# A two-layer streaming encoder step: roots of the latents and queries move from GpSimd to ScalarE and VectorE, and work at the start is reordered

### What does this kernel compute?

```python
def rmsnorm(x, g):
    y = xf * lax.rsqrt(jnp.mean(xf * xf, axis=-1, keepdims=True) + EPS)
    return (y * g).astype(x.dtype)

def ada_modulation(c, w, b):
    m = jax.nn.silu(c) @ w + b
    return jnp.split(m, 6, axis=-1)

def mla_project(h, pos, p):          # h: modulated norm of x
    a = h @ w_in                     # D_MODEL 1024 -> 384 + 256 + 64
    cq, ckv, kr = jnp.split(a, [Q_LORA_RANK, Q_LORA_RANK + KV_LORA_RANK], axis=-1)
    cq, ckv = rmsnorm(cq, g_qa), rmsnorm(ckv, g_kva)
    q = (cq @ w_q_up).reshape(B, T, N_HEADS, QK_NOPE_DIM + QK_ROPE_DIM)
    qn = rmsnorm(q[..., :QK_NOPE_DIM], g_qn)
    qr = rope(rmsnorm(q[..., QK_NOPE_DIM:], g_qr), pos)
    kr = rope(rmsnorm(kr, g_kr), pos)
    return qn, qr, ckv, kr

def mla_keys(ckv, w_uk, g_kn):       # cached latents (1024 per stream) and new ones
    return rmsnorm(jnp.einsum('bkl,lhd->bkhd', ckv, w_uk), g_kn)
```

### What does the change do?

- Latent and query roots: the inverse root (GpSimd: add, then power -0.5) becomes a square root on ScalarE and a reciprocal on VectorE. GpSimd keeps the key roots and the rotations.
- Key units 6 and 7 are cut into parts and placed between the last weight pieces.
- The first transfers: `w_uk`'s first half goes in two transfers; the first keys go out on ScalarE's queue, and ScalarE waits for them before it issues its small transfers.
- Query transposes come ahead of the latent ones of the same tile, on TensorE and ScalarE.
- VectorE: key sum 6 comes earlier, the third late sum ahead of the third latent norm. In the key stage the modulation's transposes come behind the key products.

```diff
# SyncE
-            sp.dma_start(w_uk[:, :, 0:512], io["w_uk"][:, :, 0:512]).then_inc(w_uk_in[0], 16)
-            sp.dma_start(cacheT_0[:, :, 0:2 * P], io["cacheT"][:, :, 0:2 * P]).then_inc(cacheT_0_in[0], 16)
-            sp.dma_start(w_uk[:, :, 512:], io["w_uk"][:, :, 512:]).then_inc(w_uk_in[1], 16)
+            for k in range(LT):
+                sp.dma_start(w_uk[:, k, 0:512], io["w_uk"][:, k, 0:512]).then_inc(w_uk_in[k], 16)
+            sp.dma_start(w_uk[:, :, 512:], io["w_uk"][:, :, 512:]).then_inc(w_uk_in[2], 16)
...
# GpSimd
-            for i in range(len(LAT) + 1):
-                if i < len(LAT):
-                    r, n = (COLS + TS if i == 1 else P), lat_slots(i)
-                    pool.wait_ge(lat_ss, i + 1)
-                    inverse_root(rs_lat[0:r, i, 0:n], ss_lat[0:r, i, 0:n], [r, n]).then_inc(lat_rs, 1)
-                    lat_rope(i)
-                if i in Q_PROJECT:
-                    s, r = Q_PROJECT[i], (P, 2 * COLS + TS)[Q_PROJECT[i]]
-                    pool.wait_ge(q_ss, s + 1)
-                    inverse_root(rs_q[0:r, s, :], ss_q[0:r, s, :], [r, 2 * H]).then_inc(q_rs, 1)
+            for i in range(len(LAT)):
+                lat_rope(i)
...
# ScalarE, at the end of lat_squares(i)
+                top, n = (COLS + TS if i == 1 else P), lat_slots(i)
+                act.wait_ge(lat_ss, i + 1)
+                act.activation(rms_lat[0:top, i, 0:n], ss_lat[0:top, i, 0:n], ACT.Sqrt, bias=eps[0:top]).then_inc(lat_rms, 1)
+
+            def q_roots(s):
+
+                r = (P, 2 * COLS + TS)[s]
+                act.wait_ge(q_ss, s + 1)
+                act.activation(rms_q[0:r, s, :], ss_q[0:r, s, :], ACT.Sqrt, bias=eps[0:r]).then_inc(q_rms, 1)
...
+            act.dma_start(cacheT_0[:, :, 0:2 * P], io["cacheT"][:, :, 0:2 * P]).then_inc(cacheT_0_in[0], 16)
+            act.wait_ge(cacheT_0_in[0], 16)
             for dst, src in ((c_cols[:], io["c_cols"]), (ident[:], io["ident"]), (ada_b[:], io["ada_b"]), (norm_g[:], io["norm_g"])):
                 act.dma_start(dst, src).then_inc(c_in, 16)
...
             kn_squares(5)
+            kn_squares(6)
             ada_copy(0)
-            kn_squares(6)
...
                 lat_squares(i)
+                if i in Q_TRANSPOSE:
+                    qT_copy(Q_TRANSPOSE[i])
                 latT_copy(i - 1)
+                if i - 1 in Q_PROJECT:
+                    q_roots(Q_PROJECT[i - 1])
                 if i == 3:
                     affine(1, range(4, KT))
-                if i in Q_TRANSPOSE:
-                    qT_copy(Q_TRANSPOSE[i])
...
# VectorE: lat_norm and q_norm (the latter with rs_q and rms_q), then the order
-                dve.wait_ge(lat_rs, i + 1)
+                top, n = (COLS + TS if i == 1 else P), lat_slots(i)
+                dve.wait_ge(lat_rms, i + 1)
+                step.run(dve.reciprocal(rs_lat[0:top, i, 0:n], rms_lat[0:top, i, 0:n]))
...
+            kn_sums(6)
             dve.wait_ge(c_in, 16 * 4)
...
-            kn_sums(6)
             kn_sums(7)
...
             late_sums(1)
+            late_sums(2)
             lat_norm(2)
-            late_sums(2)
             late_sums(3)
...
# TensorE
-            kn_project(PT - 2, halves=(0,))
-            for k in range(2, KT):
+            kn_project(PT - 2, parts=((0, 0), (0, 1)))
+            for k in range(2, KT - 2):
                 ada_products(k)
-            kn_project(PT - 2, halves=(1,))
+            kn_project(PT - 2, parts=((1, 0), (1, 1)))
+            ada_products(KT - 2)
+            kn_project(PT - 1, parts=((0, 0), (0, 1)))
+            ada_products(KT - 1)
+            kn_project(PT - 1, parts=((1, 0),))
             pe.wait_ge(c_in, 16 * 4)
             ada_transpose(0)
-            kn_project(PT - 1)
+            kn_project(PT - 1, parts=((1, 1),))
             for i in range(len(LAT)):
...
+                if i in Q_TRANSPOSE:
+                    q_transpose(Q_TRANSPOSE[i])
                 if i >= 2:
                     lat_transpose(i - 1)
-                if i in Q_TRANSPOSE:
-                    q_transpose(Q_TRANSPOSE[i])
...
             for t in range(PT):
-                ada_begin(KN_SLOT0 + t)
                 if t in RK_TILE:
                     rk_transpose(RK_TILE[t])
                 kn_project(KN_NEW + 1 + t, H if t == 0 else None)
+                ada_begin(KN_SLOT0 + t)
```

More of the change, by code:

```diff
@@ L100 @@
 LAT = [(TS, P, 0), (0, TS, PT)] + [(TS + P * t, P, t) for t in range(1, PT)]
+W_UK_PARTS = ((0, 0), (0, 1), (1, 0))
 KN_UNITS = 2 * PT + 1
@@ L202, in build_program @@
     ss_q, rs_q = (new(f"{n}_q", [P, 2, 2 * H]) for n in ("ss", "rs"))
+    rms_lat, rms_q = new("rms_lat", [P, PT + 1, 3]), new("rms_q", [P, 2, 2 * H])
     ss_k, rs_k = (new(f"{n}_k", [P, KN_UNITS, H]) for n in ("ss", "rs"))
@@ L276, in build_program @@
     gains_in = sem("gains_in")
-    w_in_in, w_uk_in, cacheT_0_in = ([sem(f"{n}_in{i}") for i in range(2)] for n in ("w_in", "w_uk", "cacheT_0"))
+    w_in_in, cacheT_0_in = ([sem(f"{n}_in{i}") for i in range(2)] for n in ("w_in", "cacheT_0"))
+    w_uk_in = [sem(f"w_uk_in{i}") for i in range(len(W_UK_PARTS))]
     w_q_in, w_ukT_in = sem("w_q_in"), sem("w_ukT_in")
@@ L285, in build_program @@
     h_own, h_act, h_dve = sem("h_own"), sem("h_act"), sem("h_dve")
-    lat_raw, lat_ss, lat_rs, kv_tok = sem("lat_raw"), sem("lat_ss"), sem("lat_rs"), sem("kv_tok")
+    lat_raw, lat_ss, lat_rms, kv_tok = sem("lat_raw"), sem("lat_ss"), sem("lat_rms"), sem("kv_tok")
     cq_ready, krn_ready, rope_tok = sem("cq_ready"), sem("krn_ready"), sem("rope_tok")
     latT_raw, latT_out = sem("latT_raw"), sem("latT_out")
-    q_raw, q_sq, q_ss, q_rs, q_ready = sem("q_raw"), sem("q_sq"), sem("q_ss"), sem("q_rs"), sem("q_ready")
+    q_raw, q_sq, q_ss, q_rms, q_ready = sem("q_raw"), sem("q_sq"), sem("q_ss"), sem("q_rms"), sem("q_ready")
     qT_raw, qT_out, qe_raw, qe_out = sem("qT_raw"), sem("qT_out"), sem("qe_raw"), sem("qe_out")
@@ L487, in lat_rope @@
                 pool.wait_ge(lat_const_in, 16 * 3)
+                if i >= 1:
+                    pool.wait_ge(rope_tok, i)
                 pool.tensor_tensor(kr_cos[0:r], src, cos[0:r, slot, :], ALU.mult)
@@ L854, in q_norm @@
                 rope = heads(qr[rope_rows])
-                dve.wait_ge(q_rs, s + 1)
+                top = (P, 2 * COLS + TS)[s]
+                dve.wait_ge(q_rms, s + 1)
+                step.run(dve.reciprocal(rs_q[0:top, s, :], rms_q[0:top, s, :]))
                 for n in range(2):
@@ L1266, in query_latents, with kn_project @@
                     mm.then_inc(qe_raw, 1)
-            def kn_project(u, latents=None, halves=(0, 1)):
+            def kn_project(u, latents=None, parts=((0, 0), (0, 1), (1, 0), (1, 1))):
                 r, t = kn_rows(u), u if u < PT else u - KN_NEW - 1
@@ L1284, in kn_project @@
                     pe.wait_ge(kn_ready, u - KN_NEW - 1)
[L1285 to L1296, removed]
+                for n, k in parts:
+                    if u == 0 and (n, k) in W_UK_PARTS:
+                        pe.wait_ge(w_uk_in[W_UK_PARTS.index((n, k))], 16)
+                    keys = (cacheT_0[:, k, t * P:(t + 1) * P] if u < PT else
+                            ckvT[:, k, 0:TS] if u == KN_NEW else ckvT[:, k, TS + t * P:TS + (t + 1) * P])
+                    mm = pe.matmul(psum[0:r, kn_banks(u) + n, :], keys, w_uk[:, k, n * 512:(n + 1) * 512],
+                                   start=k == 0, stop=k == LT - 1)
+                    if (n, k) == (1, LT - 1):
+                        mm.then_inc(kn_raw, 1)
+                    if latents is not None:
+                        query_latents(latents + 2 * (LT * n + k))
             def kn_transpose(t):
```

### Where does the old version spend its time?

One profiled execution on the slowest core, in us unless ns is written; L12 is line 12 of the kernel. 1 busy time (PEld: TensorE's weight loads), 2 busy tenths in 40 slices (PEclk: granted clock), 3 DMA queues, 4 the chain that ended last, 5 costly groups with the idle time before them and its releaser, 6 DMA issues.

```text
span 600.4 us, 9599 instructions; the slowest of 8 cores (595.5 to 600.4 us)
## 1 busy us (share of the span) xinstructions
PE 575.9 (96%) x3861; PEld 467.2 (78%) x3861; DVE 299.3 (50%) x647; ACT 168.7 (28%) x411; POOL 71.7 (12%) x111
## 2 busy tenths in 40 slices
PE   4978987999999999999999999999999999999998
PEld 1424543554455577799999999999999999999998
DVE  0762167142344588889877756712244488320000
ACT  1714355222323522223323220002543323220000
POOL 0651336162322100000000000000000000000000
PEclk9997998999999999999999999999999999999999
DMA  8999994429943893679999999997999849999000
GB/s 197 328 340 292 308 340 167 141 82 297 336 166 141 232 330 141 200 258 329 335 338 342 345 341 320 339 340 251 327 342 304 275 154 307 338 343 340 13 11 11
DMA packets 31835, 155.19 MB, mean 258 GB/s; under 512 B 6496, under 2 KB 11248, under 8 KB 14640
## 3 DMA queue, kind: packets, MB, share of 16 engines
q1 hardware_dynamic: 31216, 154.45, 77.4%
q10 hardware_dynamic: 576, 0.14, 0.1%
HBM read 153.73 MB, written 0.85 MB: 257 GB/s over the span
## 4 chain that ended last, share of the span: by engine, by line
PE 85%; DVE 5%; DMA 4%; ACT 2%; POOL 2%; issue 1%; SPq 0%; DVEq 0%; ACTq 0%; POOLq 0%
PE psum L1422 50%; PE psum L1291 9%; PE psum L1395 5%; PE psum L1194 5%; PE psum L1157 3%; DMA ring<-in_pieces 2%; PE psum L1351 2%; DMA w_uk<-in_w_uk 2%; DVE row_junk L809 1%; PE psum L1378 1%; PE psum L1306 1%; PE psum L1362 1%; PE psum L1202 1%; PE psum L1405 1%; DVE x L941 1%
## 5 line engine op out<-in xcount | busy, mean ns | idle before, releaser
L809 DVE CUSTOM_DVE_ANT_0 row_junk<-ring,c_rows,ada_b 128x1024 bf16<-128x1024 f32 x64 | 80.4, 1280 | 0.0
L941 DVE SCALAR_TENSOR_TENSOR x<-psum,mod,x 128x128 f32<-128x128 f32 x64 | 15.8, 288 | 102.6 <-PE psum L1422 102.6
L642 ACT ACTIVATE relu<-scaled 128x128 f32<-128x128 f32 (+1 forms) x128 | 38.3, 347 | 86.6 <-DVE scaled L966 86.4
L1422 PE MATMUL psum<-hT,ring 128*128 128x146 f32 x416 | 54.6, 288 | 0.2 <-ACT hT L626 0.2
L966 DVE TENSOR_TENSOR scaled<-psum,rs_own 128x146 f32<-128x146 f32 x80 | 24.8, 310 | 58.2 <-PE psum L1422 57.8
L1422 PEld LDWEIGHTS psum<-hT,ring 128*128 128x128 f32 x416 | 52.7, 189 | 0.5 <-ACT hT L626 0.5
L1422 PE MATMUL psum<-hid,ring 128*128 128x144 f32 x384 | 48.0, 286 | 0.0
L1422 PEld LDWEIGHTS psum<-hid,ring 128*128 128x128 f32 x384 | 47.4, 190 | 0.0
L1194 PE MATMUL psum<-w_in,xall 128*128 128x320 f32 (+1 forms) x144 | 42.9, 451 | 0.0
L1291 PE MATMUL psum<-w_uk,cacheT 128*128 128x512 f32 x64 | 32.9, 666 | 7.9 <-DMA cacheT<-in_cacheT 7.8
L1194 PEld LDWEIGHTS psum<-w_in,xall 128*128 128x128 f32 (+1 forms) x144 | 26.1, 187 | 16.6 <-issue 6.3
(11 more groups left out here) (246 smaller groups left out, 996.1 us busy)
## 6 DMA issues: line engine op xcount, KB each, us to landing
ring<-in_pieces SPq DMA_DIRECT2D x52, 1024.0 KB, 14.5
ring<-in_ada_rows SPq DMA_DIRECT2D x16, 1024.0 KB, 7.4
wide_cache<-in_pieces SPq DMA_DIRECT2D x6, 1024.0 KB, 15.9
wide_keys<-in_pieces SPq DMA_DIRECT2D x6, 1024.0 KB, 16.4
wide_cqT<-in_pieces SPq DMA_DIRECT2D x6, 1024.0 KB, 13.7
wide_ckv_tok<-in_pieces SPq DMA_DIRECT2D x6, 1024.0 KB, 18.2
wide_junk<-in_pieces SPq DMA_DIRECT2D x6, 1024.0 KB, 19.3
wide_ckvT<-in_pieces SPq DMA_DIRECT2D x6, 1024.0 KB, 17.1
```

The costliest lines, as they stand in the source:

```text
L642: ins = act.activation(out[:, c0:c1], t[:, c0:c1], func, bias=t[:, OWN + v:OWN + v + 1])
L809: dve.tensor_tensor_reduce(row_junk[:, n % 2, :], homes[HOME[PIECES + i]][:, half * D:(half + 1) * D], c_rows[:, :, v], 1.0, ada_b[:, bloc ...
L941: ins = dve.scalar_tensor_tensor(x[:, m, c0:c1], bank_of(g)[:, c0:c1], per_k(gate, m, v), x[:, m, c0:c1], ALU.mult, ALU.add)
L1422: mm = pe.matmul(bank_of(g, width), w[:, n % 8 * P:(n % 8 + 1) * P], operand[:, k, :], start=k == 0, stop=k == kt - 1)
```

### What were the times without the change?

| | before |
|---|---|
| median of 3 runs | 602.25 us (601.71 to 602.45) |
| the profiled execution's time / its span | 602.35 us / 600.4 us |
| TensorE busy | 575.9 us (96%) |
| VectorE, ScalarE, GpSimd busy | 299.3, 168.7, 71.7 us |
| chain that ended last | PE 85%, DVE 5%, DMA 4%, ACT 2%, POOL 2% |
| moved by DMA | 155.19 MB, mean 258 GB/s |

### What was predicted before the run?

TensorE, busy for 96% of the span, was taken as the bound: time shrinks only where it idles, runs at a low clock or holds back filling work. Minus 5 and minus 3 gave minus 8 us: 594.3 us, range 590.5 to 599.

### Faster or slower?

Change in run time: -1.0%.

The changed kernel took 595.07 and 597.13 us (mean 596.1); its ratio to the kernel before is 0.990, with a 95% interval of 0.986 to 0.994. So it is faster, by 1.0%, or 6 us of 602.25.

What follows compares the result with a forecast made beforehand.

Steps and rivals of the forecast that it cites:

- the first term: Ahead of the first latent projection: fewer key products left behind the eighth weight piece's landing, minus 5 us.
- the second: In 79.3 to 104.5 us: the query and latent roots leave GpSimd and shorten the chain, minus 3 us counted.
- Step 1, the landing: Until 47.3 us transfers decide; the eighth weight piece should land within a microsecond of where it was.
- Step 1, the work behind the landing: Before the first latent projection: 6.2 of 7.1 us of key products could go, waits keep 1.2 us; minus 5.
- The way to a slower time that the prediction named: ScalarE's small transfers queue behind large ones, squares start late, the fill is lost, ScalarE stalls latent tiles: 605 us.
- Step 2: In 79.3 to 104.5 us: ScalarE and VectorE roots save 4 us, idle time of 5.3 us caps it, 3 counted.
- Step 3: Behind 110 us TensorE hardly waits, so what arrives earlier is kept.

### Why the total came out near the forecast while both of its terms missed

The main cause of the measured gain is that the roots left GpSimd. Moved alone into the kernel before, they took the median core from 597.3 to 590.8 us; put back alone into the changed kernel, they took it from 590.2 to 597.2 us (cores at a mean granted clock above 0.98). All else in the change adds up to nothing: 597.2 us without the roots, against 597.3 us before. The forecast was 594.3 us (minus 8), and 596.1 us was measured (minus 6). That these are close is luck: the first term was forecast at minus 5 and gave nothing, and the second was forecast at minus 3 and gave 6.8 us.

- **Step 1, the landing: the eighth weight piece lands within a microsecond of where it did.** This step failed. In the slowest core of each trace it landed at 47.2 us before and at 52.7 us in the changed kernel, and the median core came to the piece's products at 50.2 in place of 46.2 us. The reason lies in the new start: ScalarE now waits for the first keys before it issues its four small transfers. They landed at 21.7 us in the slowest core, against 11.8 us in that of before. With them came late the squares (ScalarE's first sums over the activations), TensorE's first modulation product, which frees a buffer for a further piece, and SyncE's issue of the last pieces and of the latent projection's weights `w_in` (43.25 in place of 35.29 us). DMA's busy share was 0.41 between 33.0 and 47.3 us, so it was not the number of bytes that set this landing. With the first transfers as before and all else changed, TensorE came to the eighth piece at 46.3 to 47.8 us and to the first latent projection at 50.8 to 51.6 us, and the median core took 588.2 us, 2.0 us less than the changed kernel.
- **Step 1, the work behind the landing: 6.2 of 7.1 us of key products leave the path, of which waits keep 1.2 us; minus 5.** The mechanism was right and the size too large. From the eighth piece's products to the first latent projection the median core took 4.3 us in place of 8.4 us, 4.1 us less. The forecast left two products of 0.43 us behind the landing. The changed kernel's trace has four there, 1.7 us, so 5.4 us could go, and 4.2 us with the 1.2 us taken off. Since the piece came 4 us later, nothing of it was left: the median core started its first latent projection at 54.6 us, against 54.7 us before, and the slowest 1.5 us later than before.
- **The same work without the late start.** Spread between the last pieces in the kernel before, with nothing else changed, the key products brought 2.7 us. The first projection then waited for its weights (1.1 us) or for its input (1.0 us), and its second half for weights again (1.7 us in one core).
- **The way to a slower time that the prediction named** (late small transfers, late squares, lost fills) is what happened, as far as the start goes: 2 us were lost by it. Its other half, a ScalarE that stalls the latent tiles, did not happen, and 605 us was far off.
- **Step 2: the roots take 4 us off a chain that has at most 5.3 us of idle time; 3 counted.** The mechanism was right, the size less than half of what came: the stretch from the first latent projection to the new keys fell from 77.5 to 70.75 us with the roots alone, 6.8 us. In the slowest core of before, 3.8 us of the idle time was one wait of TensorE, for a latent tile's root that stood behind the query root in GpSimd's program. The other 3 us came from the clock: behind that wait TensorE ran at a granted clock of 0.64 (mean over 8.9 us), and sixteen products took 6.36 in place of 4.57 us. With the roots moved, alone or with the rest, that wait is gone; with them put back it is there again, and sixteen products behind it take 6.01 us. The cap on the gain, the idle time of the stretch, left out what the idle time causes behind itself. The Trainium skill, ScalarE: Activation LUTs, "What it computes", advises such a pair for an inverse root, "VectorE's reciprocal followed by a `Sqrt` ACTIVATE". Its reason there is accuracy, which no run here shows. The price the traces do show: here, with the square root first, the pair took 0.30 + 0.24 us for the queries' 16 columns, where GpSimd's pair took 1.17 + 3.71 us.
- **Step 3: behind 110 us what comes early is kept.** This held: from the first new key product to the first value product the median core took 72.7 us before and 72.5 us after.

The gain in time (6 us) is smaller than that of the median core (7.1 us) because the time is that of the slowest core, and the cores lie further apart: their first latent projections come between 50.9 and 58.4 us, before between 53.4 and 57.0 us. That the late start spread them is not shown, since with the roots alone moved they lie between 50.1 and 55.9 us.

Left open: which part of the new start costs, the wait in front of the small transfers or the finer first transfers. They were put back together. The trace has the first small transfer issued at 9.21 us behind that wait, in place of 0.73 us, which speaks for the wait, but this is argued and not shown. Nor was it tried to keep both roots on GpSimd and only do the latent tile's ahead of the query's, so how much of the 6.8 us comes from the order and how much from the cheaper roots is open; the latent tile's squares were done at 94.3 us, and its root began at 98.98 us.

### What carries over to other kernels?

Look for an engine whose program puts a slow job of one chain ahead of a short job of another: TensorE's list of waits named no releaser for the 3.8 us here, and only the rows of the engine further up the chain, GpSimd, did. Price a wait of TensorE by the wait and by the clock of the products behind it, here 3.8 and 3 us. And before a transfer is moved or made to wait, follow everything that starts on its semaphore, down to the buffers whose release lets another queue go on: 136 KB of constants held back the last two weight pieces and 2.8 MB of projection weights here.

### What did the runs show of the hardware that was not expected?

- Four transfers of 8, 64, 48 and 16 KB on ScalarE's queue took 5.9, 6.4, 7.0 and 11.0 us from issue to landing when they were issued at 9 to 11 us, behind the megabytes that SyncE had issued, and 1.6, 5.2, 6.2 and 9.6 us when issued at 0.7 to 2.2 us. A queue of its own did not keep them from the load. The Trainium skill, DMA: Bandwidth & Descriptors, "Issuing engines are not separate DMA queues", says that queues of different issuing engines share the same DMA engines; these numbers agree.
- GpSimd's power of 128 x 16 elements took 3.71 us, of 128 x 2 elements 0.71 us; ScalarE's square root took 0.30 and 0.30 us for the same two.
- At a granted clock of 0.81 in the latent stage the same change of the roots was worth 1.2 us in that stage, at 1.00 it was worth 6.8 us. The wait for the latent tile's transposes was 1.02 us in the first case and 3.77 us in the second: a slower TensorE hides part of the other engines' chain, so such a change should be judged at both clocks.
